# Attention scores of a hybrid trunk by pairs of heads on the two row halves of TensorE, exponentials by halves of the keys

### What does this kernel compute?

```
u = rmsnorm(h, norm_g); z = u @ w_in
y_rg  = rglru(rg_x, ...) * silu(rg_gate)                        # 512 channels, recurrence
y_fox = forgetting_attention(fq, fk, fv, ff, ...) * silu(f_gate) # 8 heads of 64
y_ml  = mlstm(mq, mk, mv, ...) * silu(m_gate)                   # 4 heads of 128
h = h + concat(y_rg, y_fox, y_ml) @ w_out
h = h + sigmoid(rmsnorm(h, ple_norm_g) @ w_ple_gate) * (p @ w_ple)
```

```
s = (q . k) * scale + c[query] - c[key];  s = -inf above the diagonal
w = softmax(s);  out = w @ v
```

### What was edited?

The query and the keys no longer carry row 64. `qT` and `keys` now hold even heads on rows 0 to 63 and odd heads on rows 64 to 127, as the transposes leave them, so ScalarE alone moves each block with one instruction and VectorE's copies are gone. One call of `scores(p)` does two heads: four fp32 products of 64 rows, even and odd head in turn, into two banks; then four fp32r products of two rows (`ones_r` by `sums_r`), which add minus the running sum as a high and a low part; then the two masks. The high and low rows are made by two VectorE instructions and placed by four DMAs. The exponential of a head is two instructions of 512 keys with a sum each, and VectorE adds the two sums. The tables of positions are new, and `w_out`'s rows 8 to 11 are used for the first half of the columns and then for the second.

```diff
-TAIL += [("w_out", r, h) for r in (8, 9, 10, 11, 0, 1, 2, 3, 4, 5) for h in range(2)]
+TAIL += [("w_out", r, h) for h in range(2) for r in range(8, 12)]
+TAIL += [("w_out", r, h) for r in range(6) for h in range(2)]
...
-PT0_AT = (11, 14, 16, 19, 21, 24, 26, 28)
-PT1_AT = (12, 15, 17, 20, 22, 25, 27, 29)
-SCORES_AT = (7, 9, *PT1_AT[:-2])
-AV_AT = tuple(i + 2 for i in PT1_AT[1::2])
-
-EARLY_AT = {14: 0, 17: 1}
+PT0_AT = (11, 14, 18, 19, 23, 24, 28, 29)
+PT1_AT = (12, 15, 19, 20, 24, 25, 29, 30)
+SCORES_AT = (7, 14, 19, 24)
+AV_AT = (19, 24, 29, 32)
+
+MAX_AT = (7, 9, 15, 16, 20, 21, 25, 26)
+GATE_T_AT = (21, 31)
+
+EARLY_AT = {14: 0, 24: 1}
...
-                    sp.dma_start(keys[FOX_D:FOX_R, :, :].rearrange("p h (b t) -> p (h b) t", t=P),
-                                 row_c[0:FOX_H * NB, :]).then_inc(l_row, 16)
+                    for e in range(2):
+                        for part, row in enumerate((row_h, row_l)):
+                            at_p = FOX_D * e + part
+                            sp.dma_start(sums_r[at_p:at_p + 1, :, :].bitcast(F32).rearrange("p q (b t) -> p (q b) t", t=P),
+                                         row[32 * e:32 * e + 32, :].bitcast(F32)).then_inc(l_row, 16)
...
-            def scores(h):
...
-                else:
-                    pe.wait_ge(s_ex, h - 1)
-                bank = S_BANKS[h % 2]
-                mm(bank[:, half(0)], qT[0:FOX_R, h, :], keys[:, h, half(0)], start=True, stop=True)
-                mm(bank[:, half(1)], qT[0:FOX_R, h, :], keys[:, h, half(1)], start=True, stop=False)
-                mm(bank[:, OWN0:], ident, mask, start=False, stop=True).then_inc(s_sc, 1)
+            def scores(p):
...
+                else:
+                    pe.wait_ge(s_ex, 4 * p)
+                for c in range(2):
+                    for e in range(2):
+                        d = slice(FOX_D * e, FOX_D * (e + 1))
+                        mm(S_BANKS[e][:, half(c)], qT[d, p, :], keys[d, p, half(c)], start=True, stop=False)
+                for c in range(2):
+                    for e in range(2):
+                        two = slice(FOX_D * e, FOX_D * e + 2)
+                        mm(S_BANKS[e][:, half(c)], ones_r[two, :], sums_r[two, p, half(c)], start=False, stop=(c == 0))
+                for e in range(2):
+                    mm(S_BANKS[e][:, OWN0:], ident, mask, start=False, stop=True).then_inc(s_sc, 1)
...
-                14: [lambda: own_k_transposes(0, (s_tr, 1))],
-                18: [lambda: own_scores(0, (s_tr, 1))],
+                15: [lambda: own_k_transposes(0, (s_tr, 1))],
+                19: [lambda: own_scores(0, (s_tr, 1))],
...
-            def probabilities(h):
+            def probabilities(h, r):
+
                 act.wait_ge(s_nm, h + 1)
-                act.wait_ge(*((s_pt, 2 * h) if h else (s_kt, NB)))
-                af(probs[:, :], S_BANKS[h % 2][:, :], ACT.Exp, bias=fox_max[:, h:h + 1], accum_out=fox_den[:, h:h + 1])\
-                    .then_inc(s_ex, 1)
+                act.wait_ge(*((s_pt, 2 * h - 1 + r) if h else (s_kt, NB)))
+                af(probs[:, half(r)], S_BANKS[h % 2][:, half(r)], ACT.Exp, bias=fox_max[:, h:h + 1],
+                   accum_out=(fox_den, fox_den1)[r][:, h:h + 1]).then_inc(s_ex, 1)
...
-            def keys_out(b):
-                dve.wait_ge(s_kt, b + 1)
-                v.tensor_copy(keys[0:FOX_D, 1:FOX_H:2, b * P:(b + 1) * P],
-                              pS[FOX_D:, b % 2 * HALF:(b % 2 + 1) * HALF].rearrange("p (h t) -> p h t", t=P)).then_inc(s_kd, 1)
```

More of the change, by code:

```diff
@@ L204, in hybrid @@
         wad = at("wad", [P, 2, RG_T, P], F32, RK + 28 * KB)
-        keys = at("keys", [FOX_R, FOX_H, S], F32, RK)
+        keys = at("keys", [P, FOX_H // 2, S], F32, RK)
+        sums_r = at("sums_r", [P, FOX_H // 2, S], FR, RK + 16 * KB)
         late_at = [(28 * KB, 44 * KB), (48 * KB, 52 * KB)]
@@ L299, in hybrid @@
         pT_l = at("pT_l", [P, KP, P], FR, o + 5 * KB)
-        row_c = at("row_c", [P, P], F32, o + 4 * KB)
+        row_h = at("row_h", [P, P], FR, o + 4 * KB)
+        row_l = at("row_l", [P, P], FR, o + 4 * KB + 512)
+        ones_r = at("ones_r", [P, P], FR, o)
         o += 6 * KB
         rstd_row = at("rstd_row", [P, S], F32, o)
-        qT = at("qT", [P, FOX_H, P], F32, o)
+        qT = at("qT", [P, FOX_H // 2, P], F32, o)
         hT_l = at("hT_l", [P, KD, P], FR, o)
@@ L703, in probs_transposes @@
                 else:
+                    pe.wait_ge(s_ex, 2 * h + 2)
                     pe.wait_ge(s_p1, h + 1)
@@ L1425, in gates_weights @@
                 dve.wait_ge(s_mi, 2)
-                gate(stt(col_c[:, 0:FOX_H * NB].rearrange("p (h b) -> p h b", b=NB), sums, -1.0, bc1(pad, FOX_H), ALU.mult, ALU.add))
+                for e in range(2):
+                    gate(stt(col_c[:, 32 * e:32 * e + 32].rearrange("p (q b) -> p q b", b=NB), sums[:, e::2, :], -1.0,
+                             bc1(pad, FOX_H // 2), ALU.mult, ALU.add))
                 gate(v.tensor_tensor(lw[:, :, :], gz[:, 12:16, :], within, ALU.subtract))
@@ L1441, in gates_maxima @@
                 dve.wait_ge(s_init, 1)
-                gate(v.tensor_copy(row_c[0:FOX_H * NB, :], pV[0:FOX_H * NB, 384:512]))
+                gate(v.tensor_copy(row_h[0:FOX_H * NB, :], pV[0:FOX_H * NB, 384:512]))
+                gate(v.tensor_tensor(row_l[0:FOX_H * NB, :], pV[0:FOX_H * NB, 384:512], row_h[0:FOX_H * NB, :], ALU.subtract))
                 gate(v.tensor_reduce(gm[0:ML_H, :], pV[0:ML_H, 128:256], AX_X, ALU.max))
@@ L1641, in _ @@
                 normalise(b + 1, FOX_K_BANK[b], eps_r[:, b:b + 1])
-                if b:
-                    keys_out(b - 1)
+                if b == 0:
+                    dve.wait_ge(s_oin, 2)
+                    v.tensor_copy(ones_r[:, :], ones).then_inc(s_or, 1)
                 if b == 2:
@@ L1657, in fox_gate @@
                 heads, cols = slice(4 * r, 4 * r + 4), slice(2 * P * r, 2 * P * r + 2 * P)
-                dve.wait_ge(s_ex, 4 * r + 4)
+                dve.wait_ge(s_ex, 8 * r + 8)
+                v.tensor_tensor(fox_den[:, heads], fox_den[:, heads], fox_den1[:, heads], ALU.add).then_inc(s_ds, 1)
+                dve.wait_ge(s_ds, r + 1)
                 v.reciprocal(fox_den[:, heads], fox_den[:, heads]).then_inc(s_fo, 1)
@@ L1684, in _ @@
                 for h in range(FOX_H):
+                    if i == MAX_AT[h]:
+                        maxima(h)
+                for h in range(FOX_H):
                     if i == PT1_AT[h]:
                         probs_out(h)
-                    if i == SCORES_AT[h]:
-                        maxima(h)
                 if i == 8:
                     y_low(0, yl[2][:, :, :], pT[:, :], yh[2][:, :, :])
-                if i == 13:
+                if i == 14:
                     y_flat = y_rg[:, :, :].rearrange("p c t -> p (c t)")
```

109 lines of the change are left out of this document (58 added, 51 removed).

### What did one profiled run look like?

How to read it: one execution, slowest core, us unless ns; L and a number is a source line. 1 busy time by engine, 2 the same in 40 slices (tenths; PEclk the granted TensorE clock), 3 DMA queues, 4 the chain that set the end, 5 groups by cost and what they waited for, 6 DMA issues and landing times. The chain is left out here.

```text
span 383.3 us, 4803 instructions; the slowest of 8 cores (377.9 to 383.3 us)
## 1 busy us (share of the span) xinstructions
PE 365.2 (95%) x1749; PEld 285.8 (75%) x1749; DVE 215.3 (56%) x389; ACT 194.5 (51%) x344; POOL 91.5 (24%) x91
## 2 busy tenths in 40 slices
PE   0999999999999999999999999999999999999995
PEld 0788877768876767777787888888888766767774
DVE  1844480645598963892744112534226879788656
ACT  2756744343956825745831002412317678665575
POOL 0100364822000064530000000266482000170230
PEclk9999999999999999999999999999999999999999
DMA  6999973400220231200410002532351984354951
GB/s 165 316 276 302 302 222 86 137 29 27 55 55 2 55 84 55 85 1 2 153 68 0 0 2 77 200 84 82 84 146 60 265 282 138 87 182 112 241 178 55
DMA packets 24279, 45.51 MB, mean 119 GB/s; under 512 B 2816, under 2 KB 3648, under 8 KB 24256
## 3 DMA queue, kind: packets, MB, share of 16 engines
q1 hardware_dynamic: 23552, 44.53, 39.4%
q10 hardware_dynamic: 704, 0.69, 0.6%
HBM read 44.64 MB, written 0.52 MB: 118 GB/s over the span
## 5 line engine op out<-in xcount | busy, mean ns | idle before, releaser
L460 POOL CAST own_h<-own_raw 128x512 fp32r<-128x512 f32 x40 | 29.4, 734 | 236.2 <-DMA own_raw<-in_w_own 193.0
L474 PE MATMUL pA<-main_h,xh 128*128 128x512 f32 x188 | 78.2, 416 | 0.8 <-DVE main_l L1285 0.5
L476 PE MATMUL pA<-main_h,xl 128*128 128x512 f32 x188 | 73.6, 392 | 0.0
L475 PE MATMUL pA<-main_l,xh 128*128 128x512 f32 x188 | 73.3, 390 | 0.0
L1285 DVE TENSOR_TENSOR main_l<-main_raw,main_h 128x512 fp32r<-128x512 f32 x82 | 59.0, 754 | 7.8 <-ACT main_h L923 7.3
L462 POOL TENSOR_TENSOR own_l<-own_raw,own_h 128x512 fp32r<-128x512 f32 x40 | 55.3, 1382 | 3.2
L923 ACT ACTIVATE main_h<-main_raw 128x512 fp32r<-128x512 f32 x82 | 48.1, 624 | 13.9 <-DMA main_raw<-in_w_all 13.0
L474 PEld LDWEIGHTS pA<-main_h,xh 128*128 128x128 f32 x188 | 35.3, 188 | 8.4 <-DVE main_l L1285 1.8
L476 PEld LDWEIGHTS pA<-main_h,xl 128*128 128x128 f32 x188 | 35.3, 188 | 7.8
L475 PEld LDWEIGHTS pA<-main_l,xh 128*128 128x128 f32 x188 | 35.4, 188 | 6.7 <-issue 0.7
L474 PE MATMUL pA<-xh,main_h 128*128 128x512 f32 x64 | 27.5, 430 | 0.3 <-ACT vals L956 0.3
(11 more groups left out here) (359 smaller groups left out, 710.5 us busy)
## 6 DMA issues: line engine op xcount, KB each, us to landing
main_raw<-in_w_all SPq DMA_DIRECT2D x40, 256.0 KB, 4.4
own_raw<-in_w_own SPq DMA_DIRECT2D x36, 256.0 KB, 2.7
main_raw<-in_w_out SPq DMA_DIRECT2D x24, 256.0 KB, 3.4
xraw<-in_xT SPq DMA_DIRECT2D x16, 256.0 KB, 8.7
xn<-in_x SPq DMA_DIRECT2D x8, 512.0 KB, 8.5
main_raw<-in_w_own SPq DMA_DIRECT2D x12, 256.0 KB, 5.0
late_raw<-in_w_gate SPq DMA_DIRECT2D x10, 256.0 KB, 8.1
main_raw<-in_w_gate SPq DMA_DIRECT2D x6, 256.0 KB, 9.6
```

The lines of the kernel that those rows point to most:

```text
L460: g.tensor_copy(own_h[i][:, :], own_raw[i][:, :]).then_inc(s_oh, 1)
L474: mm(bank, st_h, mv_h, start=first, stop=False)
L475: mm(bank, st_h, mv_l, start=False, stop=False)
L476: return mm(bank, st_l, mv_h, start=False, stop=last)
```

### How long did it take before?

| | |
|---|---|
| median of 3 runs | 383.69 us (383.19 to 433.15) |
| the profiled execution's own time | 385.12 us |
| its span, slowest core (core 2) | 383.3 us |
| spans of all cores | 377.9 to 383.3 us |
| TensorE / VectorE / ScalarE / GpSimd busy | 95% / 56% / 51% / 24% |
| granted TensorE clock, as a share of full speed | 0.997 to 1.000 |

### Faster or slower?

Change in run time: -0.35%.

The changed kernel takes 382.13 us (median of 8 runs, 381.29 to 382.86) beside 383.48 us for the kernel before in the same session (8 runs). The ratio is 0.9965, 95% interval 0.9950 to 0.9981: 1.35 us less, where 2.2 was forecast; within 2% of no change, as 0.95 of the chance had it. Some executions are slow, with a lower granted clock on some of the cores (0.84 on four of them in one of 425.81 us), and ratios and intervals leave them out, here the one of 433.15 us before. The profiled execution took 381.63 us, its span is 379.8 us (core 2), and the cores lie between 377.1 and 379.8.

The account below looks back on a forecast made before the run. TensorE, busy 365.2 of 383.3 us, was taken as the bound. Scores -3.84, `ml_n` -0.6, new waits +2.2 and the end 0 gave -2.2 us: 381.5 from 383.69, own range 380.3 to 382.8, 8 in 10 from 379.2 to 384.6.

Parts of the forecast that it names:

- Row halves run together (1.72 us): A pair's four fp32 score products on TensorE run side by side on two row halves: 1.72 us, not 3.44.
- Four places or five: Record places for a pair's fp32 products: four of 0.43 us taken (1.72), five (2.15) if program order binds.
- Changes of shape (0.30 us a pair): Three changes of row count in a pair's scores on TensorE cost 0.3 us, possibly 0 or 0.6.
- `ml_n` (-0.6): Without VectorE's key copies, the mLSTM output comes 0.6 us earlier and TensorE's wait for it goes: -0.6 us.
- The new waits (+2.2): TensorE's tail waits for VectorE and ScalarE: 3.2 us walked, less 1.0 for earlier waits, net +2.2; bounds 0 to 3.5.
- Halves of the exponential (0.16 a head): Two 512-key exponentials on ScalarE take 1.24 us instead of 1.08: 0.16 more a head, counting only where TensorE waits.
- Gates' chain and `kw` (0 for both): Two more VectorE gate instructions cost 0 to 0.5 us, later transposes give back up to 0.7; together 0.
- The end (0): The late chunks' load issue moves with TensorE, so the end changes by 0; bounds -0.4 to +1.5 us.
- the first (the waits don't bite): Rival: VectorE and ScalarE keep up in the tail, or TensorE saves more; 379.3 us, chance 0.16.
- The second (half a gain): Rival: five record places and unpaired two-row products in the scores, perhaps 1 us of waits; 383.8 us, chance 0.13.
- The third: Rival: row halves do not run together, so a pair's four fp32 products cost 3.44 us; 388.0 us, chance 0.08.
- the fourth (the end stays, +1.5): Rival: the saving is made, but memory sets when late chunks land; +1.5 us, 383.0 us, chance 0.06.

Follow-up runs that it names:

- e5: Changed kernel with both heads' score products taken from rows 0 to 63, so no neighbour uses the other row half: 389.04 us, ratio 1.0142.
- e1: Changed kernel with both products of the even head ahead of both of the odd head, instead of in turn: 382.16 us, ratio 0.9953.
- e7: Changed kernel with one exponential of 1024 keys a head, placed where the second half stood: 381.97 us, ratio 0.9955, tail 58.00 us.
- e4: Kernel before the change with chunks 10 to 13 of the tail placed later in ScalarE's list: 383.99 us, ratio 1.0007.
- e6: Changed kernel with only ScalarE's order altered (gate parts, chunks and `yh` moved) and VectorE's use of the second gate parts one position later: 380.08 us, ratio 0.9915.
- e3: Changed kernel without the two-row products, so the running sum is left out of the scores: 380.48 us, ratio 0.9908, tail 57.11 us.

### Why the prediction came out as it did

The sign and the size class held, and both mechanisms of the sum were there: the row halves run in pairs, and new waits take most of the saving back. But two terms of the tail's sum were mis-sized by 2.1 us together, and some 1.2 us from places that I had put at nothing brought the time back near the forecast. 382.13 lies within the forecast's own range, 380.3 to 382.8, but the tail by itself gave a tenth of what the sum said. That the total is near is luck, and no proof of the sum. Of the signs that the prediction named, TensorE's busy time fell by 2.8 us and not by about 4, a pair took 3.14 us, just above 2.8 to 3.1, and the wait for `main_l` near 313 didn't come; the others came as named.

- **Row halves run together (1.72 us).** Right in mechanism: 1.92 us with two transitions in it, and e5 shows the alternative at 3.63. The row of the column halves was a sound witness. The Trainium skill, "TensorEngine Tiling (Array Packing)", "Theoretical Speedup", has up to twofold; the runs show 3.63 / 1.92 = 1.9.
- **Four places or five.** Four. My reason was weaker than it looked: I wrote that the pairs come out because two neighbours use different halves. e1 has no such neighbours but one, and four places all the same. The Trainium skill, "TensorE: Matmul & The Clock Gate", "The mechanism", says that matmuls start in program order; by that rule e1's eight records would need seven places of 0.43 us, an estimate of 3.0 us, but its timeline shows 1.92, and a record that starts at 303.49 beside one at 303.48, with all others of the even head between them in the list. The measurement decides. What in TensorE does this, the trace does not show.
- **Changes of shape (0.30 us a pair).** The mis-sized term of the first part. They cost 0.68 - 0.18 = 0.50 inside the pair (3.14 instead of 2.94 in all) and 0.09 ahead of it. The scores saved 4 x 0.76 = 3.04 in place of 3.84 us, and 0.07 to 0.10 in front of each is lost to what stands there, a step or transposes.
- **`ml_n` (-0.6).** Right: the wait is gone, the steps lost 0.65.
- **The new waits (+2.2).** The other mis-sized term: 3.6. The walk's list was good: 1.3 at position 19 (1.19 measured), 0.5 for `mg_t` (0.46), 0.3 for head 0's second transposes (0.33), 0.3 and 0.15 later (0.35 and 0.18); only the 0.5 for `main_l` near 313 did not come. The wait for `main_l` in the list is in the middle, as before. These are 2.5 us where the walk had 3.2. The credit of 1.0 us for waits before was right in size, though it was a guess (a third of 3.1): before, the eight second transposes start 0.24 to 0.40 us behind the last product instead of 0.23, 1.0 us in all on core 4. Wrong were three things beside the walk. A stop was priced at its idle time, where each of the five costs 0.16 us more ahead, 0.8 in all. Three stops of 0.25 us, 0.8 in all, were not seen; they stand at second transposes, as the ones before did. And all transposes together cost 0.74 us more than before, behind stops and in front of the pairs, of which the walk had nothing. Together 2.5 + 0.8 + 0.8 + 0.7 - 1.0, less 0.2 as 20 steps instead of 22 stand behind an fp32 group and begin 0.09 slower, is the 3.6.
- **Halves of the exponential (0.16 a head).** 0.23 to 0.26, and I counted them only in the walk; e7 shows that undoing them is worth 1.2 us of tail, a third of the 3.6.
- **Gates' chain and `kw` (0 for both).** The chain took its upper bound, +0.5, though by `xc` and not by `main_l`; the `kw` side gave 0.8, more than the 0.7 allowed. Net -0.3 in the middle (243.97 to 243.64).
- **The end (0).** 19.75 and 19.71 in the median core: right there. But the late loads, which I had coming 0.4 us earlier against the tail and kept as a bound only, are issued 0.9 us earlier against its end, and the single cores with a long end are shorter: 20.04 to 19.78 in the mean, 1.9 us less on core 2.
- **Slow cores.** Not in the sum at all. Before, a late load could stop the evacuation (1.3 us on core 1) or lengthen the end (1.9 us on core 2). Tail, middle and end of the median core explain 0.2 + 0.3 = 0.5 us of 1.35. By the mean over the cores of the same two profiles it is 0.39 in the tail (59.63 to 59.24), 0.14 in the middle and 0.26 in the end, 0.8 in all. The mean of the cores' spans over timed runs is 379.7 us for the kernel before, as run beside the experiments, and 378.6 for the changed kernel, 1.1 less; e1, which differs from it in an order alone, has 378.8 beside 379.7 in one session, 0.9 less. The interval of the ratio allows 0.7 to 1.9 us. That the rest is from late loads is argued from these cores' rows and from the counts over all profiles; it is not shown, since e4, which was to show it in the kernel before, brought a wait of its own and left the end as it was.

As for the rivals: the first (the waits don't bite) has its counterfactual in e6, where they nearly don't: its 380.08 us beside the forecast 379.3. The second (half a gain) has about the right size for the tail but the wrong reason. The third is e5, but for its two-row products, which still go in pairs: 389.04 beside 388.0. Of the fourth (the end stays, +1.5) nothing shows: the median core's end moved with TensorE.

### What carries over to other kernels?

Where a busy engine gets shorter, walk the lists of those that serve it first: here the order on ScalarE, a gate's parts and chunks ahead of an evacuation, was worth 2.4 us, more than half of what the change saved on TensorE in the scores (3.1), and it cost nothing to change. Price a stop of TensorE by the starts around it and not by the idle time in the list of waits: here it was 0.16 us more ahead of each, 0 to 0.3 behind, and stops of 0.25 us were not in the list at all. In an engine that works in order, put what may come late from memory behind what another engine waits for, and look at each core, not only at the slowest one of one profile.

### What did the hardware show that I had not expected?

- fp32 products on different row halves start within 0.02 us of each other when three records of the same half stand between them in TensorE's list (e1), as well as when they alternate.
- Changes of the number of rows, 128 to 64 to 2 to 128, add some 0.1 us at the distances on both sides of the change, 0.6 us a pair with the one in front. At the two-row products the type changes as well, and the runs don't separate the two there; from 64 rows to 128 in one type (e3) it is 0.52 instead of 0.43.
- Splitting an exponential with a sum in two costs 0.23 us on ScalarE, more than the 0.09 of one more sum read-out: each 512-element exponential takes 0.57 to 0.59 to its read-out, a 1024-element one 1.02.
